# Storing the moving weights with even columns first, and reading the two halves in turn

**Trace summary.** The page is one execution under the profiler, slowest core; times in us unless marked ns, Lnnn a source line. Parts: engine busy times, 40 slices in busy tenths (PEclk is TensorE's granted clock), DMA queues, the critical chain, the costliest instruction groups (busy, mean ns, idle before and its releaser), DMA issues.

```text
span 2141.2 us, 35391 instructions
## 1 busy us (share of the span) xinstructions
PE 2111.6 (99%) x14966; PEld 1930.9 (90%) x14966; DVE 1429.8 (67%) x2066; ACT 903.0 (42%) x1069; POOL 27.2 (1%) x52
## 2 busy tenths in 40 slices
PE   9999999999999999999999999999999999999998
PEld 8998999999989989999899768888888879999996
DVE  4556878676557557877775677887766447666665
ACT  4344356343334334474443363222344344443442
POOL 0000000000000000000000000000000000000000
PEclk9999999999999999999999999999999999999999
DMA  9654555566556555555566432222121332243331
GB/s 356 226 191 188 197 189 190 221 254 249 197 224 252 217 193 197 197 193 210 208 238 231 157 138 79 79 79 79 40 79 54 115 118 85 94 146 96 124 124 60
DMA packets 29758, 351.42 MB, mean 164 GB/s; under 512 B 3280, under 2 KB 5728, under 8 KB 9120
## 3 DMA queue, kind: packets, MB, share of 16 engines
q1 hardware_dynamic: 24688, 313.42, 39.8%
q0 software_dynamic: 4912, 35.74, 4.8%
HBM read 348.08 MB, written 1.06 MB: 163 GB/s over the span
## 4 chain that ended last, share of the span: by engine, by line
PE 93%; DVE 3%; ACT 2%; DVEq 1%; issue 1%; ACTq 0%; DMA 0%; SPq 0%
PE banks L809 13%; PE banks L804 12%; PE banks L805 12%; PE banks L957 12%; PE banks L1045 7%; PE banks L1121 6%; PE banks L1120 6%; PE banks L1124 6%; PE banks L821 3%; PE banks L1139 2%; PE banks L1135 2%; PE banks L1136 2%; PE banks L1317 2%; PE banks L1318 2%; PE banks L1316 2%; PE banks L913 1%
## 5 line engine op out<-in xcount | busy, mean ns | idle before, releaser
L2162 DVE TENSOR_TENSOR w_lo<-ring,w_hi 128x2048 fp32r<-128x2048 f32 x290 | 662.2, 2290 | 392.6 <-ACT w_hi L1567 384.6
L1567 ACT ACTIVATE w_hi<-ring 128x2048 fp32r<-128x2048 f32 x289 | 553.9, 1917 | 676.8 <-PE banks L809 449.0
L804 PE MATMUL banks<-x_hi,w_hi 128*128 128x256 f32 x2112 | 498.0, 278 | 0.2 <-ACT w_hi L1567 0.2
L805 PE MATMUL banks<-x_lo,w_hi 128*128 128x256 f32 x2112 | 496.9, 277 | 0.0
L804 PEld LDWEIGHTS banks<-x_hi,w_hi 128*128 128x128 f32 x2112 | 397.4, 188 | 1.1 <-issue 1.1
L805 PEld LDWEIGHTS banks<-x_lo,w_hi 128*128 128x128 f32 x2112 | 397.3, 188 | 0.0
L809 PE MATMUL banks<-x_hi,w_lo 128*128 128x256 f32 x2112 | 285.2, 278 | 1.0 <-DVE w_lo L2162 1.0
L809 PEld LDWEIGHTS banks<-x_hi,w_lo 128*128 128x128 f32 x2112 | 261.4, 188 | 1.4 <-DVE w_lo L2162 1.4
L1120 PE MATMUL banks<-x_hi,w_hi 128*128 128x512 f32 (+1 forms) x656 | 231.5, 366 | 0.0
L1121 PE MATMUL banks<-x_lo,w_hi 128*128 128x512 f32 (+1 forms) x656 | 224.7, 356 | 0.0
L1604 ACT ACTIVATE arena<-banks 128x512 f32<-128x512 f32 (+5 forms) x178 | 79.9, 471 | 272.0 <-PE banks L1124 163.6
(11 more groups left out here) (384 smaller groups left out, 2813.2 us busy)
## 6 DMA issues: line engine op xcount, KB each, us to landing
ring<-weights SPq DMA_DIRECT2D x147, 2048.0 KB, 7.8
arena<-mods POOLq DMA_DIRECT2D x11, 2048.0 KB, 11.4
bcast<-lnrows POOLq DMA_DIRECT2D x12, 512.0 KB, 5.0
ring<-weights SPq DMA_DIRECT2D x2, 1024.0 KB, 10.3
arena<-bounds POOLq DMA_DIRECT2D x14, 128.0 KB, 4.0
filt_sb<-filt POOLq DMA_DIRECT2D x2, 609.0 KB, 21.9
xrow<-x SPq DMA_DIRECT2D x2, 512.0 KB, 4.2
arena<-hy_consts POOLq DMA_DIRECT2D x1, 1024.0 KB, 15.4
```

Source lines behind the costliest of these rows:

```text
L804: nc.tensor.matmul(out, hi[:, k, t * P:(t + 1) * P], x_h[:, k, :], start=k == 0, stop=False)
L805: nc.tensor.matmul(out, hi[:, k, t * P:(t + 1) * P], x_l[:, k, :], start=False, stop=False)
L1567: nc.scalar.activation(hi, raw, ACT.Copy).then_inc(w_hi_done, 1)
L2162: v.tensor_tensor(lo, raw, hi.bitcast(F32), ALU.subtract).then_inc(w_lo_done, 1)
```

**Starting point.**

| what | value |
|---|---|
| time, median of 3 runs | 2136.28 us |
| the profiled execution: its time, its span | 2143.06 us, 2141.2 us |
| mean granted TensorE clock | 0.996 |
| TensorE matmul busy (PE) | 2111.6 us, 99%, 14966 matmuls |
| TensorE weight load busy (PEld) | 1930.9 us, 90% |
| VectorE busy (DVE) | 1429.8 us, 67% |
| ScalarE busy (ACT) | 903.0 us, 42% |
| chain of waits, share of PE | 93% |

**Computes.**

```
def swiglu(x, w1, w2):
    g, u = jnp.split(x @ w1, 2, axis=-1)
    return (jax.nn.silu(g) * u) @ w2
...
    x = layer_norm(ALPHA * x + 0.5 * swiglu(x, ffn_w1[l, 0], ffn_w2[l, 0]), ...)
    ...
    return (g_a * y_a + g_b * y_b) @ w_o          # end of the first block's mixer
...
    return jnp.concatenate([hy * jax.nn.silu(g_hy), att * jax.nn.silu(g_att)], axis=-1) @ w_out   # even mixer
...
    q, k, v, o, z, gates = _split(h @ w_in, ODD_SPLITS)     # odd mixer
    ...
    return (h * jax.nn.silu(z)) @ w_out
```

**Change tried.** Each group of 512 (or 256) columns of the weights that move is stored by the host with its even columns first and its odd ones behind. TensorE's moving operand then has the access pattern that takes one element of the first half, one of the second half, the next of the first half, and so on: the output columns come out in their natural order, and the result is the same. Consecutive elements of the moving operand are 256 (or 128) float32 apart, which is 1024 (or 512) bytes, where they were 4 bytes apart. The blocks that only serve as stationary weights, the rounding, the transfers, the numbers of instructions and the order of the work are as before.

```diff
--- before.py
+++ after.py
@@ -600,6 +600,10 @@
         for h in row_halves:
             row_counts[h] = len(row_counts) + 1 - sum(ends_rows(half_keys[g]) is not None for g in row_counts)
 
+        def woven(ap):
+
+            return ap.rearrange("p (a b) -> p b a", a=2)
+
         def half_views(h):
 
 
@@ -954,7 +958,7 @@
                     out = yacc[:, r, half * 512:(half + 1) * 512]
                     pieces = ((src_hi, lo),) if low else ((src_hi, hi), (src_lo, hi))
                     for p, (g, w) in enumerate(pieces):
-                        mm = nc.tensor.matmul(out, g[:, k, r * P:(r + 1) * P], w[:, u, :],
+                        mm = nc.tensor.matmul(out, g[:, k, r * P:(r + 1) * P], woven(w[:, u, :]),
                                               start=k == 0 and p == 0 and not low, stop=k == depth - 1 and low)
                     if low and k == depth - 1:
                         mm.then_inc(full[4 + 2 * r + half], 1)
@@ -1132,11 +1136,11 @@
                 rows_ = slice(r * P, (r + 1) * P)
                 hi_ready(h)
                 for k in range(KT):
-                    nc.tensor.matmul(out, x2_hi[:, k, rows_], hi[:, k, :], start=k == 0, stop=False)
-                    nc.tensor.matmul(out, x2_lo[:, k, rows_], hi[:, k, :], start=False, stop=False)
+                    nc.tensor.matmul(out, x2_hi[:, k, rows_], woven(hi[:, k, :]), start=k == 0, stop=False)
+                    nc.tensor.matmul(out, x2_lo[:, k, rows_], woven(hi[:, k, :]), start=False, stop=False)
                 lo_ready(h)
                 for k in range(KT):
-                    mm = nc.tensor.matmul(out, x2_hi[:, k, rows_], lo[:, k, :], start=False, stop=k == KT - 1)
+                    mm = nc.tensor.matmul(out, x2_hi[:, k, rows_], woven(lo[:, k, :]), start=False, stop=k == KT - 1)
                 return mm
 
             def turn_all(src):
@@ -1313,9 +1317,10 @@
                     rows_ = slice(r * P, (r + 1) * P)
                     out_ = banks[:, plan[seg]["y", *key(h, r)][0], :]
                     if low:
-                        return nc.tensor.matmul(out_, s_hi(k, rows_), lo[:, u, :], start=False, stop=k == 2 * KT - 1)
-                    nc.tensor.matmul(out_, s_hi(k, rows_), hi[:, u, :], start=k == 0, stop=False)
-                    return nc.tensor.matmul(out_, s_lo(k, rows_), hi[:, u, :], start=False, stop=False)
+                        return nc.tensor.matmul(out_, s_hi(k, rows_), woven(lo[:, u, :]), start=False,
+                                                stop=k == 2 * KT - 1)
+                    nc.tensor.matmul(out_, s_hi(k, rows_), woven(hi[:, u, :]), start=k == 0, stop=False)
+                    return nc.tensor.matmul(out_, s_lo(k, rows_), woven(hi[:, u, :]), start=False, stop=False)
 
                 hi_ready(n)
                 if last:
@@ -3004,6 +3009,12 @@
                                            ALU.add).then_inc(S2["out_ready"], 1)
 
 
+def woven_columns(m):
+
+    n = m.shape[-1]
+    return m.reshape(m.shape[:-1] + (n // 2, 2)).swapaxes(-1, -2).reshape(m.shape)
+
+
 def weight_blocks(i):
 
     def block(m):
@@ -3014,7 +3025,7 @@
     def units(m):
 
         k = m.shape[0] // P
-        u = [m[j * P:(j + 1) * P, h * 512:(h + 1) * 512] for h in range(2) for j in range(k)]
+        u = [woven_columns(m[j * P:(j + 1) * P, h * 512:(h + 1) * 512]) for h in range(2) for j in range(k)]
         u += [np.zeros_like(u[0])] * (-len(u) % KT)
         return [np.stack(u[j:j + KT], 1).reshape(P, BLK) for j in range(0, len(u), KT)]
 
@@ -3060,7 +3071,7 @@
         return m.reshape(KT, P, n).transpose(1, 0, 2).reshape(P, BLK)
 
     def tall(m):
-        u = [m[j * P:(j + 1) * P, h * 512:(h + 1) * 512] for h in range(2) for j in range(2 * KT)]
+        u = [woven_columns(m[j * P:(j + 1) * P, h * 512:(h + 1) * 512]) for h in range(2) for j in range(2 * KT)]
         return [np.stack(u[j:j + KT], 1).reshape(P, BLK) for j in range(0, len(u), KT)]
 
     def modulation(*numbers):
@@ -3070,15 +3081,15 @@
     w = i["e_w_in_2"][0]
     q0 = 4 * D
     out += [block(*[w[:, p * D + c * P:p * D + (c + 1) * P] for p in (1, 2, 0, 3)]) for c in range(KT)]
-    out.append(block(w[:, q0 + D:q0 + D + 512]))
+    out.append(block(w[:, q0 + D:q0 + D + 256], woven_columns(w[:, q0 + D + 256:q0 + D + 512])))
     g0 = q0 + D + 512
     out += [block(w[:, q0 + 256 * j:q0 + 256 * (j + 1)], w[:, g0 + 256 * j:g0 + 256 * (j + 1)]) for j in range(4)]
     out += tall(i["e_w_out_2"][0]) + modulation(11)
     w = i["o_w_in_2"][0]
     for h in range(ML_HEADS):
         wide = [w[:, a + 256 * h:a + 256 * (h + 1)] for a in (2 * D, 4 * D, 6 * D)]
-        out.append(block(w[:, P * h:P * (h + 1)], w[:, D + P * h:D + P * (h + 1)], wide[0]))
-        out.append(block(wide[1], wide[2]))
+        out.append(block(w[:, P * h:P * (h + 1)], w[:, D + P * h:D + P * (h + 1)], woven_columns(wide[0])))
+        out.append(block(woven_columns(wide[1]), wide[2]))
     out += tall(i["o_w_out_2"][0])
     return out
 
```

**Estimate beforehand.** The prediction took TensorE to bound the kernel from end to end, with a doubled pitch of the touched matmuls adding 560 us, nothing hidden: 2136 + 560 = 2696 us, range 2130 to 2720 us.

**Outcome.** Change in run time: -1.1%.

The changed kernel takes 2113.01 us (median of 4 runs, 2109.06 to 2115.66), the kernel before 2136.17 us (median of 4, 2133.2 to 2139.47). The ratio is 0.989, with a 95% interval of 0.9865 to 0.9914: about 23 us, or 1.1%, less.

A forecast was written before the change was run, and what follows sets the result against it.

The forecast's parts named there:

- What bounds the kernel: Whole kernel: TensorE bounds it, matmuls busy 99% of the span; any change of matmul pitch goes fully into the time.
- Which matmuls and how many: Down, w_o and output projections: 1824 matmuls of 512 columns; values and output gates: 1248 of 256; together 560 us.
- The price of a jump: Moving operand of those fp32r matmuls: no two neighbours share a 16-byte line, so the pitch doubles, +560 us; slower 0.76.
- The other side of the forecast: Same matmuls: one clock in 17 lost to in-order reading, turns avoid it: 6% less pitch, 33 us, 2103 us; faster 0.08.

**Why the prediction was wrong.**

**The cause of the outcome.** The time fell from 2136.17 to 2113.01 us because each matmul whose weights move takes fewer clocks to stream its columns when it reads two halves in turn: 215.8 ns from start to start where it was 226.7 ns at 512 columns (264 matmuls of a down projection: 56.98 us against 59.85), and 111 ns where it was 117.5 at 256. There are 1824 of the first and 1248 of the second, which makes 27.4 us, and the two traces differ by 27.3 us. (The medians differ by 23.2 us; so close an agreement of single traces is partly luck, since executions of one kernel lie up to 14 us apart.) With the 256-column ones put back in order, the kernel took 2119.91 us, ratio 0.9928 (0.9902 to 0.9954) to the kernel before. Why two halves in turn need fewer clocks than plain order is not shown; a model follows below.

**What bounds the kernel: right.** The forecast said that TensorE bounds it throughout, that the pitch of a matmul is set by the streaming of its columns, and that a change of pitch goes into the time undamped. That held: 27.4 us by pitches, 27.3 us by spans, with DVE busy 1428.8 us and ACT 902.5 us, where it was 1429.8 and 903.0 us.

**Which matmuls and how many: right.** 1824 x 0.227 + 1248 x 0.117 = 560 us of streaming were touched; that share shrank by 4.9%.

**The price of a jump: wrong, and it carried the whole sum.** The forecast let the pitch double, +560 us, because no two neighbours of the new order share a 16-byte line. It treated the stream as one reader that wants its neighbours together. The runs contradict that. Two streams in turn cost 215.8 ns at 16, 64, 128 and 1024 bytes apart: no rise at all, but a fall of 10.9 ns. About double came only for other orders: 453 and 461 ns when each half is also read at a step of four or eight elements, and 488, 434 and 461 ns with 8, 32 and 128 streams in turn. The Trainium skill ("Advanced Engine Details and Errata", Memory Cachelines) asks for at least two hits on a 16-byte line. Counted between neighbours of the order, as the forecast did, the measurement goes against it: plain order has the hits and takes 226.7 ns, halves in turn have none and take 215.8.

**A model that fits part of the runs.** Count the hits apart for the elements at odd and at even positions of the order, as if two readers shared the stream:

| order | elements that each of the two takes from a 16-byte line at one visit | visits in 512 columns | pitch, ns | clocks |
|---|---|---|---|---|
| halves in turn, and two streams 16 to 128 bytes apart | 4 | 128 | 215.8 | 518 |
| in order | 2 | 256 | 226.7 | 544 |
| halves in turn, each at a step of 2 | 2 | 256 | 226.7 | 544 |
| two streams 8 bytes apart | 2 | 256 | 226.7 | 544 |
| halves in turn, each at a step of 4 | 1 | 512 | 453 | 1088 |
| at a step of 8 | 1 | 512 | 461 | 1107 |

544 / 256 and 1088 / 512 are both 2.125 clocks for a visit. By that price the last column follows from the third, to within 2%, except in the first row, where 128 x 2.125 = 272 clocks of visits would be hidden behind the 512 columns. In this model plain order loses one clock for every 16 columns because its 256 visits take 544 clocks; the change halves the visits, and the columns themselves become the limit. That there might be two readers was thought of before the last four rows were measured; the price of a visit was worked out afterwards, and no run tests it or shows the readers themselves.

It fails for other orders that were measured. With one element a visit it gives 453 ns, but halves in turn in runs of 2 took 333 ns, the order 0 2 4 6 1 3 5 7 took 340 ns, four streams in turn 283 ns (512 bytes apart) and 269 ns (16 bytes apart), 32 streams 434 ns and eight streams 488 ns. With two elements a visit it gives 226.7 ns, but runs of 4, 8, 16 and 32 took 250, 243, 240 and 237 ns. So what the read path does stays open; shown are the pitches of the orders.

**What was ruled out.** That any pattern of more than one dimension is faster: with the second and third quarter swapped and 128 neighbours in a row the kernel took 2137.55 us, ratio 1.0005 (0.9989 to 1.0021). That an innermost dimension of two is what helps: with one, and each half at a step of four elements, the pitch was 453 ns. That the reading of the stationary values is the cause: at a step of two it left a turned stream at 215.9 ns and made an ordered one slower, 233.3 ns. The values that stream through the array and their order are the same before and after, since the storage undoes the pattern, and the granted clock was 0.996 in both, so neither data nor clock is the cause.

**The other side of the forecast.** It named the right place: one clock in 17 lost to reading in order, which turns between halves might avoid, with 33 us and 2103 us. The place was right, but the stated range began at 2130 us and so left this outcome out, the chance of 0.08 was far too low, and the size a little high: 6 clocks of the 32 stay at 512 columns, which leaves 26 x 1824 clocks or 19.8 us there, and the 256-column matmuls stop at 111 ns. What stays is what the Trainium skill ("TensorE: Matmul & The Clock Gate", Back-to-back issue gap) lists for an isolated matmul of 512 columns, 518 cycles; the trace has exactly that after the change, and 544 before. For 256 columns that table has 262 cycles, 109 ns; the trace has 111, and 118 to 119 with the stationary values at a step of two, which suggests that the load has a part in it there. A pitch 6% above its number of columns, on an engine that is busy 99% of the span, was the strongest fact in the rows, and it spoke for this side. Nothing in the rows spoke for a doubled pitch.

**What to carry to other kernels.**

Where fp32r matmuls stream back to back, work out the pitch in clocks. In this kernel 544 for 512 columns is plain order, and 518 is what two streams in turn give, 4.8% less, with at least 16 bytes between the streams and step one in each. The order must be undone in storage, which adds nothing to the device time where the host lays out the weights. Don't go by how far neighbours lie apart, and don't try runs or more than two streams: here everything but two single-element streams was as slow as plain order or slower.

**What was unexpected of the hardware.**

- Reading the moving operand from one address to the next is not its fastest order: 226.7 ns against 215.8 for 512 fp32r columns.
- Halves in turn in runs of 2 cost 333 ns and single elements in turn 216, with the same halves and the same bytes.
- The order in which the stationary values are read can slow the stream. A stationary step of two elements adds 6.5 ns at 512 columns to an ordered stream and nothing to a turned one.
- Matmuls of 256 columns in order have two pitches for the same line, which stay for long stretches: before the change, eight of them take 0.91 us at one place and 0.94 at another, 113 against 118 ns. There are 7104 of them on the three lines of the up projections and like products (L804, L805, L809), so this could make much of the scatter between executions of one kernel (2130.65 to 2145.0 us for the kernel before). Two traces bear that out in part: the one of the kernel before and the one with the quarters swapped differ by 7.6 us; their moving weights take the same time to 0.1 us, and 3.1 us of the difference lies on those three lines. What switches between the two pitches is open.

```profile
102.52 0.91 PE banks L809 x8
...
300.36 0.94 PE banks L809 x8
```
